# Retention outputs turned by DMAs, the norm weight moved into the gate, accumulators copied whole, a new order in the last quarter of attention

**Trace summary.** How to read it: one execution, slowest core, us unless ns; L and a number is a source line. 1 busy time by engine, 2 the same in 40 slices (tenths; PEclk the granted TensorE clock), 3 DMA queues, 4 the chain that set the end, 5 groups by cost and what they waited for, 6 DMA issues and landing times.

```text
span 1699.3 us, 27770 instructions; the slowest of 8 cores (1690.5 to 1699.3 us)
## 1 busy us (share of the span) xinstructions
PE 1585.7 (93%) x9676; PEld 774.0 (46%) x9676; DVE 755.4 (44%) x1458; ACT 626.9 (37%) x944; POOL 289.8 (17%) x358
## 2 busy tenths in 40 slices
PE   0599999799999998999998889999999999999999
PEld 0144444344444455555555554444444444444444
DVE  4744434444465484554555874455522212212111
ACT  3222211222233656777677863225222211211100
POOL 0500101000103150111245541011100101000100
PEclk9899999899999999999999999999999999999999
DMA  9976859766737131000212227347444436644533
GB/s 254 265 168 149 173 115 206 179 155 154 152 78 148 30 70 32 17 19 17 49 31 45 45 33 162 77 69 174 64 92 75 80 64 120 138 80 78 93 72 96
DMA packets 95863, 175.00 MB, mean 103 GB/s; under 512 B 41328, under 2 KB 45552, under 8 KB 95728
## 3 DMA queue, kind: packets, MB, share of 16 engines
q0 software_dynamic: 34416, 92.32, 32.9%
q1 hardware_dynamic: 60224, 78.80, 15.6%
q10 hardware_dynamic: 1088, 2.10, 0.5%
HBM read 240.46 MB, written 16.78 MB: 151 GB/s over the span
## 4 chain that ended last, share of the span: by engine, by line
PE 83%; DMA 6%; DVE 4%; issue 3%; ACT 2%; POOL 0%; SPq 0%; DVEq 0%; ACTq 0%; POOLq 0%
PE pp L609 17%; PE pp L605 17%; PE pp L631 15%; PE pp L910 10%; PE pp L1155 7%; PE pp L1610 5%; PE pp L1126 4%; DMA arena<-w_ada 3%; PE pp L1658 3%; ACT arena L1136 2%; DMA arena<-xT 2%; PE pp L1627 1%; PE pp L1636 1%; DVE arena L329 1%; DMA arena<-f1w 1%
## 5 line engine op out<-in xcount | busy, mean ns | idle before, releaser
L605 PE MATMUL pp<-arena 128*128 128x512 bf16 x1376 | 327.4, 381 | 12.9 <-DMA arena<-f1w 8.4
L609 PE MATMUL pp<-arena 128*128 128x512 bf16 x1376 | 326.8, 380 | 0.0
L631 PE MATMUL pp<-arena 128*128 128x512 bf16 x1408 | 308.6, 382 | 8.5 <-DVE arena L706 5.7
L694 DVE TENSOR_TENSOR arena<-arena,pp 128x512 bf16<-128x512 f32 x176 | 120.8, 688 | 399.1 <-PE pp L609 386.8
L654 ACT ACTIVATE arena<-pp 128x512 f32<-128x512 f32 x176 | 104.9, 597 | 461.1 <-PE pp L605 459.7
L1136 ACT ACTIVATE arena<-pp 128x1024 bf16<-128x1024 f32 x256 | 247.8, 1023 | 60.5 <-PE pp L1126 59.8
L631 PEld LDWEIGHTS pp<-arena 128*128 128x128 bf16 x1408 | 138.3, 98 | 179.7 <-issue 17.6
L605 PEld LDWEIGHTS pp<-arena 128*128 128x128 bf16 x1376 | 135.0, 98 | 177.7 <-issue 16.8
L609 PEld LDWEIGHTS pp<-arena 128*128 128x128 bf16 x1376 | 135.0, 98 | 163.5 <-issue 2.2
L910 PE MATMUL pp<-arena 128*128 128x512 bf16 (+1 forms) x896 | 182.1, 355 | 4.2 <-DMA arena<-w_qk 3.3
L1155 PE MATMUL pp<-arena 128*128 128x129 bf16 x2048 | 160.3, 221 | 8.6 <-DVE arena L1176 8.6
(11 more groups left out here) (152 smaller groups left out, 1249.4 us busy)
## 6 DMA issues: line engine op xcount, KB each, us to landing
arena<-w_ada SPq DMA_DIRECT2D x72, 512.0 KB, 9.4
arena<-f1w POOLq DMA_DIRECT2D x44, 512.0 KB, 10.2
arena<-f2w POOLq DMA_DIRECT2D x44, 512.0 KB, 7.1
x_kept<-arena SPq DMA_DIRECT2D x32, 256.0 KB, 6.6
arena<-x_kept SPq DMA_DIRECT2D x16, 512.0 KB, 5.5
outT<-arena SPq DMA_DIRECT2D x16, 512.0 KB, 5.5
arena<-xT SPq DMA_DIRECT2D x12, 512.0 KB, 20.3
arena<-f1w POOLq DMA_DIRECT2D x16, 384.0 KB, 15.0
```

The source lines that it names most:

```text
L605: mm = pe.matmul(ps(2 * q), lhsT=W1s[n][j % 3][:, k, fl * 128:(fl + 1) * 128], rhs=HTG[n][half][:, k, :], start=(k == 0), stop=(k == NCH - 1))
L609: mm = pe.matmul(ps(2 * q + 1), lhsT=W3s[n][j % 3][:, k, fl * 128:(fl + 1) * 128], rhs=HTG[n][half][:, k, :], start=(k == 0), stop=(k == N ...
L631: mm = pe.matmul(ps(4 + half), lhsT=W2s[n][j % 2][:, f, dl * 128:(dl + 1) * 128], rhs=GT[n][:, f, half * 512:(half + 1) * 512], start=(f = ...
L694: dve.tensor_tensor(out=GT[n][:, f, half * 512:(half + 1) * 512], in0=SL[n][q], in1=ps(up_bank(n, tg, m) + 1), op=ALU.mult).then_inc(GLU.s ...
```

**Starting point.**

| quantity | before |
|---|---|
| time, median of 3 runs (lowest to highest) | 1702.8 us (1701.22 to 1702.96) |
| time of the profiled execution | 1701.03 us |
| its span on the slowest core | 1699.3 us (cores 1690.5 to 1699.3) |
| PE busy | 1585.7 us, 93% |
| VectorE busy | 755.4 us, 44% |
| ScalarE busy | 626.9 us, 37% |
| GpSimd busy | 289.8 us, 17% |
| chain that ended last | PE 83%, DMA 6%, DVE 4%, issue 3%, ACT 2% |

**Reference program.**

```python
def token_mixing(h, positions, w_in, b_merge, ..., ret_norm, w_branch_a, w_branch_r, w_out, lam_init):
    z = h @ w_in
    qa, ka, va, qr, kr, vr, ret_gate, merge_a, merge_r = jnp.split(z, split_idx, axis=-1)
    # differential attention: two softmaxes per head, o = P0 V - lam * P1 V
    oa = diff_attention(rope(rmsnorm(qa)), rope(rmsnorm(ka)), va, lam)
    oa = (rmsnorm(oa, da_subln) * (1.0 - lam_init)).reshape(b, s, DA_V_W)
    # retention, forward and backward, in chunks of 128 with a running state
    y_f = retention_chunkwise(qr, kr, vr, lg_f)
    y_b = jnp.flip(retention_chunkwise(jnp.flip(qr, 2), jnp.flip(kr, 2), jnp.flip(vr, 2), lg_b), 2)
    y = (y_f + y_b).transpose(0, 2, 1, 3).astype(h.dtype)
    y = rmsnorm(y, ret_norm).reshape(b, s, RET_V_W) * jax.nn.silu(ret_gate)
    merged = (jax.nn.sigmoid(merge_a + b_merge[0]) * (oa @ w_branch_a)
              + jax.nn.sigmoid(merge_r + b_merge[1]) * (y @ w_branch_r))
    return merged @ w_out

# per layer: x += 0.5*g1*ffn1(norm(x)); x += g2*token_mixing(norm(x)); x += 0.5*g3*ffn2(norm(x))
```

**Change tried.**

- The retention output YG is transposed by two DMAs of SyncE a pair of chunks (`sp_y_turned`) instead of by PE and an eviction of VectorE. Only the last pair keeps the old way.
- The weight `ret_norm` was applied in that eviction, a scalar per partition. It is now multiplied into the gate by VectorE: ScalarE writes silu in f32 to one of two buffers `SGF`, and `dve_rg_gain` multiplies into `SG`, 16 times in the gate stage. The packed constant grows from 1 to 128 columns.
- `dve_epi` copies both accumulators whole (2x259 columns) and raises `EVA` behind that copy; the reciprocal and the combination read the copy.
- In the last quarter: PE's state matmuls come at step 0 instead of 2, without transposes; ScalarE's square of y at step 1 instead of 0, its epilogue at 4 instead of 5, its reciprocal root of y at 5 instead of 4; VectorE's state update and square of the epilogue at step 1 instead of 3, the gating of y ahead of the epilogue's output; GpSimd's cast of the state at step 2 instead of 4.

```diff
+    SGF = [view(116 * K + i * 2 * K, F32, [4, 128]) for i in range(2)]
-    AC0 = view(o, F32, [2, 130]); ONE_ = view(o + 2080, BF16, [2, 128])
+    AC = view(o, F32, [2, 260]); ONE_ = view(o + 2080, BF16, [2, 128])
...
     def act_rg(act, n):
         act.wait_ge(TZ.sem, TZ.at(('rg', n)))
+        if n >= 2:
+            act.wait_ge(SGG.sem, SGG.at(n - 2))
+        act.activation(out=SGF[n % 2], in_=ps(n % 6).rearrange("p (h v) -> p h v", h=4), func=AF.Silu).then_inc(
+            BANK[n % 6].sem, 1)
+
+    def dve_rg_gain(dve, n):
+        dve.wait_ge(BANK[n % 6].sem, BANK[n % 6].at(('rg', n)))
         if n == 8:
-            act.wait_ge(ROP.sem, ROP.at('tac'))
-        act.activation(out=SG[:, n], in_=ps(n % 6).rearrange("p (h v) -> p h v", h=4), func=AF.Silu).then_inc(
-            BANK[n % 6].sem, 1)
+            dve.wait_ge(ROP.sem, ROP.at('tac'))
+        dve.tensor_tensor(out=SG[:, n], in0=SGF[n % 2], in1=GRET.unsqueeze(1).broadcast_to([128, 4, 128]),
+                          op=ALU.mult).then_inc(SGG.sem, SGG.up(n))
...
+    def sp_y_turned(sp, p):
+        sp.wait_ge(YGD.sem, YGD.at(p))
+        for ci, n in enumerate(rqk_pair(p)):
+            sp.dma_start(out=YT[:, n], in_=YG[:, ci].rearrange("p h v -> p (h v)"), transpose=True).then_inc(
+                YTD.sem, YTD.up((p, ci), 16))
...
-        for P in range(31):
+        for P in range(32):
+            if P > 24:
+                sp_y_turned(sp, P - 17)
...
     def dve_epi(dve, P):
...
-        dve.reciprocal(out=RCP, in_=acc[:, :, 258]).then_inc(EPD.sem, EPD.up((P, 'rc')))
-        dve.tensor_copy(out=AC0[:, :, 0:129], in_=acc[:, :, 0:129]).then_inc(EPD.sem, EPD.up((P, 'a0')))
-        dve.wait_ge(EPD.sem, EPD.at((P, 'a0')))
-        dve.scalar_tensor_tensor(out=RL, in0=AC0[:, :, 128], scalar=NLAM[:, 0:1], in1=RCP, op0=ALU.mult,
+        dve.tensor_copy(out=AC[:, :, 0:259], in_=acc[:, :, 0:259]).then_inc(EVA.sem, EVA.up(P))
+        dve.wait_ge(EVA.sem, EVA.at(P))
+        dve.reciprocal(out=RCP, in_=AC[:, :, 258]).then_inc(EPD.sem, EPD.up((P, 'rc')))
+        dve.wait_ge(EPD.sem, EPD.at((P, 'rc')))
+        dve.scalar_tensor_tensor(out=RL, in0=AC[:, :, 128], scalar=NLAM[:, 0:1], in1=RCP, op0=ALU.mult,
                                  op1=ALU.mult).then_inc(EPD.sem, EPD.up((P, 'rl')))
         dve.wait_ge(EPD.sem, EPD.at((P, 'rl')))
         for qt in range(2):
-            o = dve.scalar_tensor_tensor(out=OE[:, qt, :], in0=ps(4 + qt, 130, 258), scalar=RL[:, qt:qt + 1],
-                                         in1=AC0[:, qt, 0:128], op0=ALU.mult, op1=ALU.add)
-        o.then_inc(EVA.sem, EVA.up(P))
+            o = dve.scalar_tensor_tensor(out=OE[:, qt, :], in0=AC[:, qt, 130:258], scalar=RL[:, qt:qt + 1],
+                                         in1=AC[:, qt, 0:128], op0=ALU.mult, op1=ALU.add)
+        o.then_inc(EPD.sem, EPD.up((P, 'oe')))
...
     def dve_y_gate(dve, p):
...
         if p > 8:
-            dve.wait_ge(QTT.sem, QTT.at(('y', p - 1)))
+            dve.wait_ge(YTD.sem, YTD.at((p - 1, 1)))
...
     def pe_fill(pe, J):
...
         elif P < 32:
-            if kp == 0 and p > 8:
-                pe_out_transposes(pe, P - 2)
-            if kp == 2:
+            if kp == (0 if p > 8 else 2):
                 pe_kv(pe, p - 1, kv_bank(p - 1))
...
     def act_fill(act, J):
...
-        if kp == 0 and P >= 25:
+        if kp == 1 and P >= 25:
             act_y_square(act, p - 1)
...
-            if kp == 4:
+            if kp == 5:
                 act_y_rs(act, p - 1)
-        if P and kp == (3 if P < 24 else 5):
+        if P and kp == (3 if P < 24 else 4):
             act_epi(act, P - 1)
...
     def dve_fill(dve, J):
...
             if kp == 1 and p > 8:
-                if p > 9:
-                    y_copy(dve, p - 2)
-                if P == 32:
-                    epi_copy(dve, 30)
+                if p < 16:
+                    dve_state(dve, p - 1, kv_bank(p - 1))
+                dve_epi_square(dve, P - 1)
...
             if kp == 3:
-                if p < 16:
+                if p == 8:
                     dve_state(dve, p - 1, kv_bank(p - 1))
-                dve_epi_square(dve, P - 1)
+                    dve_epi_square(dve, P - 1)
...
             if kp == 6:
-                dve_epi_out(dve, P - 1)
                 if p > 8:
                     dve_y_gate(dve, p - 1)
+                dve_epi_out(dve, P - 1)
...
     def dve_mixer(dve):
-        for g in (2, 3):
-            for c in range(NCH):
-                dve_normed(dve, 'm', g, c)
+        for q in range(2 * NCH):
+            dve_normed(dve, 'm', 2 + q // NCH, q % NCH)
+            if q % 2 and q > 1:
+                dve_rg_gain(dve, q // 2 - 1)
+        for n in range(NCH - 1, NT):
+            dve_rg_gain(dve, n)
```

More of the change, by code:

```diff
@@ L31 @@
 PA_COLS = {'ones': 128, 'bada': 72, 'gains': 24}
-PB_COLS = {'bm': 16, 'dec': 8, 'gsub': 128, 'gret': 1, 'lqk': 256, 'gc': 128, 'gs': 128, 'sgn': 64, 'inv': 64,
+PB_COLS = {'bm': 16, 'dec': 8, 'gsub': 128, 'gret': 128, 'lqk': 256, 'gc': 128, 'gs': 128, 'sgn': 64, 'inv': 64,
            'et': 128, 'dg': 128, 'idx': 256, 'jc': 2}
@@ L924, in act_rg @@
         act.wait_ge(TZ.sem, TZ.at(('rg', n)))
+        if n >= 2:
+            act.wait_ge(SGG.sem, SGG.at(n - 2))
+        act.activation(out=SGF[n % 2], in_=ps(n % 6).rearrange("p (h v) -> p h v", h=4), func=AF.Silu).then_inc(
+            BANK[n % 6].sem, 1)
+    SGG = sig('gate_with_gain')
+    def dve_rg_gain(dve, n):
+        dve.wait_ge(BANK[n % 6].sem, BANK[n % 6].at(('rg', n)))
         if n == 8:
-            act.wait_ge(ROP.sem, ROP.at('tac'))
-        act.activation(out=SG[:, n], in_=ps(n % 6).rearrange("p (h v) -> p h v", h=4), func=AF.Silu).then_inc(
-            BANK[n % 6].sem, 1)
+            dve.wait_ge(ROP.sem, ROP.at('tac'))
+        dve.tensor_tensor(out=SG[:, n], in0=SGF[n % 2], in1=GRET.unsqueeze(1).broadcast_to([128, 4, 128]),
+                          op=ALU.mult).then_inc(SGG.sem, SGG.up(n))
     def z5(ap):
@@ L1003, in write_program @@
     OTD = sig('attention_out_in')
+    YTD = sig('retention_out_in')
+    def sp_y_turned(sp, p):
[3 more added lines that the diff above has]
+                YTD.sem, YTD.up((p, ci), 16))
     def sp_qk_turned(sp, pr, n):
@@ L1032, in sp_turns @@
                 sp_rqk_turned(sp, P - 16, 0)
-            if P:
+            if 1 <= P < 31:
                 sp_attention_out(sp, P - 1)
@@ L1175, in dve_epi @@
         for qt in range(2):
-            o = dve.scalar_tensor_tensor(out=OE[:, qt, :], in0=ps(4 + qt, 130, 258), scalar=RL[:, qt:qt + 1],
-                                         in1=AC0[:, qt, 0:128], op0=ALU.mult, op1=ALU.add)
-        o.then_inc(EVA.sem, EVA.up(P))
+            o = dve.scalar_tensor_tensor(out=OE[:, qt, :], in0=AC[:, qt, 130:258], scalar=RL[:, qt:qt + 1],
+                                         in1=AC[:, qt, 0:128], op0=ALU.mult, op1=ALU.add)
+        o.then_inc(EPD.sem, EPD.up((P, 'oe')))
     def dve_epi_square(dve, P):
-        dve.wait_ge(EVA.sem, EVA.at(P))
+        dve.wait_ge(EPD.sem, EPD.at((P, 'oe')))
         for qt in range(2):
@@ L1185, in dve_epi_square @@
                 EPD.sem, EPD.up((P, 'sq', qt)))
-        dve.tensor_tensor(out=SQE, in0=AC0[:, :, 128], in1=AC0[:, :, 128], op=ALU.mult).then_inc(
+        dve.tensor_tensor(out=SQE, in0=AC[:, :, 128], in1=AC[:, :, 128], op=ALU.mult).then_inc(
             EPD.sem, EPD.up((P, 'ss')))
@@ L1225, in pe_kv @@
             pe.wait_ge(BANK[6].sem, BANK[6].at(('rv', NT - 1)))
+        if i > 7:
+            pe.wait_ge(B67.sem, B67.at(i))
         before = BANK[b].take(('kv', i))
@@ L1383, in pe_y_transpose @@
     def pe_y_transpose(pe, p):
-        if p == 8:
-            pe.wait_ge(IDL.sem, IDL.at('all'))
         pe.wait_ge(YGD.sem, YGD.at(p))
@@ L1393, in y_copy @@
         dst = two_places(BF16, 72 * K + a * 1024, 72 * K + b * 1024, 512)
-        eng.tensor_scalar(out=dst, in0=ps_bf(7, 1024).rearrange("p (c x) -> p c x", c=2), scalar1=GRET, scalar2=None,
-                          op0=ALU.mult).then_inc(BANK[7].sem, 1)
+        eng.tensor_copy(out=dst, in_=ps_bf(7, 1024).rearrange("p (c x) -> p c x", c=2)).then_inc(BANK[7].sem, 1)
     def pe_fill(pe, J):
@@ L1426, in pe_out_transposes @@
     def pe_out_transposes(pe, P):
[L1428 to L1432, removed]
+        if P == 30:
+            pe.wait_ge(IDL.sem, IDL.at('all'))
+        pe.wait_ge(B67.sem, B67.at(15))
+        if P == 31:
+            pe_y_transpose(pe, 15)
+        pe_epi_transpose(pe, P)
     def act_fill(act, J):
@@ L1494, in dve_fill @@
         else:
+            if kp == 1 and P == 32:
+                epi_copy(dve, 30)
             if kp == 1 and p > 8:
-                if p > 9:
-                    y_copy(dve, p - 2)
-                if P == 32:
-                    epi_copy(dve, 30)
+                if p < 16:
+                    dve_state(dve, p - 1, kv_bank(p - 1))
+                dve_epi_square(dve, P - 1)
             if kp == 2 and p > 8:
```

(9 more changed lines are left out.)

**Predicted.** No engine is full in the last quarter; PE idles 14.6 us. Rounds of 9.8 to 10.2 us instead of 11.05 save 7 to 10 us, the gate costs under 1: 1702.8 - 9 = 1693.8 us, range 1689.5 to 1699.

**Outcome.** New time over old: 1.0131, so slower.

The kernel after takes 1725.27 us (median of 5, 1721.56 to 1729.22) against 1702.8 us before (1701.22 to 1702.96); the ratio is 1.0131, 95% interval 1.0103 to 1.0159. It is slower by about 22 us, where 1693.8 us had been forecast. Executions in which the cores of one die ran at a lower clock than the others are left out of every time and ratio given here, and for two experiments too few remained to form a ratio.

What follows compares the result with a forecast made beforehand.

Steps and rivals of the forecast that it cites:

- The accumulators are free earlier: Head of each last-quarter round: accumulators free after one copy of about 0.68 us, PE goes on about 1.0 us earlier.
- VectorE keeps about 68 us of work in the quarter: Last quarter of attention: ordered work on ScalarE (70 us) and VectorE (68) limits rounds to 9.8 to 10.2 us, from 11.05.
- The later square of y takes ScalarE's wait out of its queue: Last quarter: ScalarE's 10.9 us wait for the copied retention output goes; PE had waited 6.1 us for a late exponential.
- Nothing in the first three quarters: First three quarters of attention: no gain expected; all 7 to 10 us were to come in the last quarter.
- The gate's multiplications cost under 1 us: Gate stage: 16 extra multiplications fall where VectorE has room, at a cost under 1 us.
- The transposes leave PE and VectorE, the DMAs have time to land: Last quarter: transposes (3.6 us) and evictions (4.4 us) mostly leave PE and VectorE; replacement DMAs have a whole round to land.
- The way to the other side: Late gain multiplications and DMA transposes hold up VectorE; no round shortens, attention starts 2 us later, 1705 us; slower: 0.04.

**Why the prediction was wrong.**

The main cause of the measured outcome: the whole copy of the accumulators moved the second operand of the combination, the VectorE operation that joins the two accumulators, from PSUM to SBUF. The combination runs at the place where GpSimd multiplies y by its gate for 2.1 us. In the kernel before the two had met there as well, without harm; with both inputs in SBUF, VectorE stood still until GpSimd was done. The pair of combinations took 2.3 to 2.5 us instead of 0.61 in each of seven rounds. The new order made this costly (with the old one and the copy the quarter took 89.5 us): it had put ScalarE's epilogue, which needs the combination, one step earlier and ahead of exponentials that PE waits for, and behind PE's longer waits the clock fell to half. With the gating merely held back until VectorE had passed the combination and its squares, and no work left out, the last quarter of attention fell from 103.3 to 79.9 us, below the 87.0 us of before.

Point by point:

- *The accumulators are free earlier, about 1.0 us a round.* The copy was sized rightly, 0.70 us (forecast 0.68). The gain was smaller: PE's wait at the head of a round fell from 7.1 us in the quarter to 2.1 us, 0.7 us a round. The 8.6 us that the forecast had for it were of a window 18 us longer than the quarter against which it set them.
- *VectorE keeps about 68 us of work in the quarter, so rounds of 9.8 to 10.2 us.* This is the step that failed. The forecast kept the combination at the 0.61 us a pair that it took while it read PSUM, for a combination that reads SBUF twice beside a GpSimd multiplication. It measured 1264 ns on average instead of 346, 12.8 us more in the quarter; VectorE was busy 80 us, and a round took 13.7 us. A row's duration was treated as a property of the operation, where it depends on the operands' places and on the neighbour. The trace of before had a sign of it. In round 24 the two squares of the epilogue, which read SBUF twice, took 1.06 and 0.68 us instead of 0.28 beside two operations of GpSimd:

```profile
923.70 2.28 POOL L1273 TENSOR_TENSOR arena<-arena 128x512 bf16<-128x512 bf16 x2 [2.36 <-DMA arena<-arena]
...
925.07 1.06 DVE L1183 SCALAR_TENSOR_TENSOR arena<-arena 128x128 f32<-128x128 f32 x1
925.93 0.67 POOL L1257 CAST arena<-arena 128x512 bf16<-128x512 f32 x1
...
926.06 0.68 DVE L1183 SCALAR_TENSOR_TENSOR arena<-arena 128x128 f32<-128x128 f32 x1
```

- *The later square of y takes ScalarE's wait out of its queue.* That wait did vanish (10.9 us to 0.0), but ScalarE's epilogue had been put one step earlier, and there it waited 16.5 us for the delayed VectorE. The exponentials come behind it in ScalarE's fixed order, and PE's wait for them grew from 6.1 to 18.0 us. With the whole old order put back and the copy kept, ScalarE waited 6.3 us there and PE 11.1 us for the exponentials, and the quarter took 89.5 us. That the epilogue's place is the part of the new order that matters is read from these waits; it was not moved by itself.
- *The clock was not in the sum at all.* After PE's waits of 1.5 to 1.66 us and mostly another 0.49 us in each round the granted clock fell to the half level (1.2 GHz) for 3.4 us, once for 6.8, and eight matmuls took 1.02 us instead of 0.61. PE was busy 80.5 us in the quarter of the slowest core, against 70.4 us for the same work with the old epilogue put back. With the retention scores computed three times, which shortened the wait from 1.66 to 1.22 us, the mean clock rose from 0.85 to 0.93 and the quarter became 5.1 us shorter with 3.1 us more PE work. So of the 16.3 us lost at least 5, and by PE's busy time up to 10, are the clock's. It comes with the new order and the held-up combinations together: the mean clock of the quarter was 0.96 to 0.98 on the slowest core with the old epilogue, with the gating held back or cut, and also with the old order, in which VectorE stands too. With the old order PE was idle for nearly as long in all (20.8 us against 23.7, means of the cores), but from round 25 on no wait was longer than 1.07 us, or 1.26 us with the copy alone. Whether the length of the single waits decides stays open.
- *Nothing in the first three quarters.* Wrong by 3.1 us. The head of a round became 0.38 us longer for VectorE, and in the third quarter, where nearly all of this loss lies, PE's tile of the retention's q and k waited for what is queued behind it, 2.9 us instead of 0.8. With the old epilogue put back the stage took 297.7 us, as before (297.4); in all kernels with the whole copy it took 300.0 to 300.7.
- *The gate's multiplications cost under 1 us.* The stage became 1.7 us longer, but not by them: it is lost before the first of them. VectorE is held up there by a GpSimd multiplication that took 4.76 us instead of 4.07, so PE waits 0.7 us longer, and the half clock around that wait lasts 6.8 instead of 3.4 us, which costs some 1.0 us more (see below).
- *The transposes leave PE and VectorE, the DMAs have time to land.* The measurements agree: with the old order and the whole copy in both, the kernel with DMA transposes and moved gain has a last quarter of 89.5 us, that with PE transposes 92.8, and PE is busy 3.3 us less in it. How much of the 3.3 us is theirs and how much is one held-up combination less was not separated.
- *The way to the other side named late gain multiplications and DMA transposes, 1705 us.* Neither was it: both were still there when the old epilogue brought the quarter down to 86.0 us, the gating held back to 79.9 us, and a gating of only 32 of 512 columns to 81.3 us.

The gain that had been forecast for the quarter does exist: with the gating held back it is 7.1 us shorter than before, at the lower end of the 7 to 10 us. Over all stages behind FFN 1 only 3.5 us of it are left, as the stages ahead still lose theirs, and two executions of that kernel (1706.49 and 1708.94 us) lie inside the range of the kernel before (1703.53 to 1712.91 us). One operand's move turned these 7 us of gain in the quarter into 16 us of loss.

The Trainium skill, "SBUF — State Buffer", section "Who interferes with whom", says that a DVE instruction with two SBUF inputs contends with a GpSimd instruction that reads SBUF, that it is an exclusive lock, and that whoever starts first decides. The traces here agree. Beside gatings of 2.13 to 2.27 us one combination of each pair took 2.06 to 2.22 us: the second where the pair had begun first, the first where the gating had. Operations with one SBUF input were not delayed by it (a reduction 1.22 us, a combination with PSUM 0.34 us).

**What to carry to other kernels.**

Freeing a PSUM buffer by an early copy moves the reads behind it to SBUF: before doing so on VectorE, look in the timeline for GpSimd operations at that place, and order the two by a semaphore where they meet. Price an operation from a row with the same operand places and the same neighbour. And in an engine that works in order, moving a small dependent operation one slot earlier, as ScalarE's epilogue here, makes all that comes behind it depend on that operation's producer.

**What the runs showed of the hardware that was not expected.**

What a held-up VectorE costs depends on the place more than on the length: with the old epilogue 15 squares at 1010 ns were held up some 11 us in all (15 times 1010 less 280 ns), nearly as much as the 12.8 us of the combinations in the kernel after, and that quarter still took 86.0 us against 103.3.

In the kernel after, no wait of PE was longer than 1.66 us from round 25 on, and the granted clock still fell to half once a round. With the retention scores computed three times the longest wait was 1.2 to 1.3 us a round, and the clock stayed full in four of seven rounds on the slowest core.

One GpSimd multiplication of 128x2048 elements, which builds a table in the gate stage, became slower with no change to itself. Timeline before and after:

```profile
551.97 4.07 POOL L799 TENSOR_TENSOR arena<-arena 128x2048 f32<-128x2048 f32 x1 [27.53 <-DVE arena L518]
```

```profile
553.63 4.76 POOL L800 TENSOR_TENSOR arena<-arena 128x2048 f32<-128x2048 f32 x1 [28.93 <-DVE arena L519]
```

Beside it VectorE's addition with two SBUF inputs takes 3.91 instead of 3.22 us, and PE's two matmuls behind it begin 0.7 us later and run at half clock. Timeline of PE before and after:

```profile
556.84 1.10 PE L494 MATMUL pp<-arena 128*128 128x512 f32 x2 [3.12 <-DVE arena L483]
```

```profile
559.21 2.05 PE L495 MATMUL pp<-arena 128*128 128x512 f32 x2 [3.84 <-DVE arena L484]
```

Around this wait the granted clock is at half for 3.4 us on seven of the eight cores before, and for 6.8 us on all eight after, of which 4.4 to 5.5 us fall on running matmuls. Half of the time in which PE runs at half clock is lost: as an estimate from these figures 1.5 us before and 2.5 us after, means of the cores. With the 0.7 us of wait this makes the 1.7 us by which the stage grew. The norm weight now takes 128 columns instead of 1 in the packed constants, so one input of that multiplication lies 508 bytes further on. In the kernel before with the whole copy alone, where the constants lie as before, it took 4.07 us and the stage 76.9 us; in the six kernels with the longer pack it took 4.76 us, and the stage 78.3 to 78.4. That the address is the reason is argued from this, it was not tried by itself.
